# Shifted copies of a short convolution's input, each made in two pieces

**Trace summary.** One profiled execution on the slowest core, in us unless ns is written; L12 is line 12 of the kernel. 1 busy time (PEld: TensorE's weight loads), 2 busy tenths in 40 slices (PEclk: granted clock), 3 DMA queues, 4 the chain that ended last, 5 costly groups with the idle time before them and its releaser, 6 DMA issues.

```text
span 1574.1 us, 20464 instructions
## 1 busy us (share of the span) xinstructions
PE 1449.6 (92%) x7352; PEld 1217.0 (77%) x7352; DVE 1160.3 (74%) x857; ACT 963.7 (61%) x852; POOL 36.5 (2%) x85
## 2 busy tenths in 40 slices
PE   7918999999964799999999999999999999999997
PEld 5817999997853578878878878877887887887885
DVE  5745444444646588888888888888888888888887
ACT  5614433333552477677777767767767767776775
POOL 1020000000001100000000000000000000000000
PEclk9959999999986799999999999999999999999999
DMA  9134555554513299989989979989998998998993
GB/s 337 63 116 152 184 181 182 185 185 164 177 61 126 76 336 373 350 321 357 369 298 375 373 282 364 377 301 355 370 345 325 365 365 299 369 366 296 376 365 143
DMA packets 186978, 432.95 MB, mean 275 GB/s; under 512 B 8226, under 2 KB 10322, under 8 KB 186954
## 3 DMA queue, kind: packets, MB, share of 16 engines
q1 hardware_dynamic: 184906, 429.96, 75.6%
q0 software_dynamic: 576, 2.62, 0.5%
q10 hardware_dynamic: 1472, 0.04, 0.1%
HBM read 429.46 MB, written 1.05 MB: 273 GB/s over the span
## 4 chain that ended last, share of the span: by engine, by line
PE 84%; DVE 7%; ACT 2%; SPq 2%; DMA 2%; issue 2%; DVEq 0%; POOL 0%; ACTq 0%; POOLq 0%
PE ps L985 26%; PE ps L987 26%; PE ps L986 26%; DVE lo L294 3%; SPq L342 2%; DMA u_shift<-proj 2%; PE ps L1160 2%; ACT hi L289 1%; PE ps L1237 1%; PE ps L1235 1%; DVE x_sb L971 1%; DVE smax L781 0%; DVE xT_lo L704 0%; PE ps L1009 0%; SPq L341 0%
## 5 line engine op out<-in xcount | busy, mean ns | idle before, releaser
L294 DVE TENSOR_TENSOR lo<-raw,hi 128x2048 fp32r<-128x2048 f32 x406 | 923.2, 2289 | 261.7 <-ACT hi L289 261.5
L289 ACT CAST hi<-raw 128x2048 fp32r<-128x2048 f32 x406 | 774.7, 1915 | 327.9 <-PE ps L987 325.8
L985 PE MATMUL ps<-hi,xT_hi 128*128 128x512 f32 (+1 forms) x1120 | 442.5, 395 | 16.6 <-DVE lo L294 12.2
L987 PE MATMUL ps<-hi,xT_lo 128*128 128x512 f32 (+1 forms) x1120 | 435.0, 388 | 0.0
L986 PE MATMUL ps<-lo,xT_hi 128*128 128x512 f32 (+1 forms) x1120 | 434.2, 388 | 0.0
L985 PEld LDWEIGHTS ps<-hi,xT_hi 128*128 128x128 f32 x1120 | 211.4, 189 | 65.7 <-DVE lo L294 18.5
L987 PEld LDWEIGHTS ps<-hi,xT_lo 128*128 128x128 f32 x1120 | 211.1, 188 | 44.3
L986 PEld LDWEIGHTS ps<-lo,xT_hi 128*128 128x128 f32 x1120 | 211.7, 189 | 41.2
L985 PE MATMUL ps<-hi,hT_hi 128*128 128x512 f32 x560 | 222.6, 398 | 2.4 <-DVE hT_lo L847 2.4
L987 PE MATMUL ps<-hi,hT_lo 128*128 128x512 f32 x560 | 222.2, 397 | 0.0
L986 PE MATMUL ps<-lo,hT_hi 128*128 128x512 f32 x560 | 222.1, 397 | 0.0
(11 more groups left out here) (198 smaller groups left out, 843.8 us busy)
## 6 DMA issues: line engine op xcount, KB each, us to landing
raw<-in_moe_w_gate SPq DMA_DIRECT2D x114, 1024.0 KB, 7.2
raw<-in_moe_w_up SPq DMA_DIRECT2D x112, 1024.0 KB, 6.8
raw<-in_moe_w_down SPq DMA_DIRECT2D x112, 1024.0 KB, 6.2
raw<-in_w_in SPq DMA_DIRECT2D x18, 1024.0 KB, 5.2
raw<-in_dense_w_gate SPq DMA_DIRECT2D x14, 1024.0 KB, 5.1
raw<-in_dense_w_up SPq DMA_DIRECT2D x14, 1024.0 KB, 5.0
raw<-in_dense_w_down SPq DMA_DIRECT2D x14, 1024.0 KB, 4.8
raw<-in_w_out SPq DMA_DIRECT2D x8, 1024.0 KB, 5.0
```

The costliest lines, as they stand in the source:

```text
L289: act.copy(hi[s % SPLIT][:], raw[s % RAW][:]).then_inc(s_hi, 1)
L294: dve.tensor_tensor(lo[s % SPLIT][:], raw[s % RAW][:], hi[s % SPLIT][:].bitcast(F32), ALU.subtract).then_inc(s_lo, 1)
L985: pe.matmul(out_ap, a_hi, b_hi, start=start, stop=False, **kw)
L987: return pe.matmul(out_ap, a_lo, b_hi, start=False, stop=stop, **kw)
```

**Starting point.**

| | before |
|---|---|
| median of 3 runs | 1575.49 us (1574.25 to 1576.34) |
| span of the profiled execution | 1574.1 us |
| PE / DVE / ACT / POOL busy | 1449.6 / 1160.3 / 963.7 / 36.5 us |
| chain that ended last | PE 84%, DVE 7%, ACT 2%, SPq 2%, DMA 2%, issue 2% |
| of it, `SPq L342` and `DMA u_shift<-proj` | 2% and 2% |

**Reference program.**

```python
def causal_depthwise_conv(u, w):
    S = u.shape[1]
    up = jnp.pad(u, ((0, 0), (CONV_K - 1, 0), (0, 0)))
    y = w[0] * up[:, 0:S]
    for i in range(1, CONV_K):
        y = y + w[i] * up[:, i:i + S]
    return y

def hybrid_mixer(h, cos, sin, w_in, sinks, conv_w, head_norm_w, w_out):
    proj = h @ w_in
    ...
    attn = sliding_window_attention(q, k, v, sinks)
    gate_b = proj[..., V_END:CB_END]
    gate_c = proj[..., CB_END:CC_END]
    hc = proj[..., CC_END:]
    conv = gate_b * causal_depthwise_conv(gate_c * hc, conv_w)     # CONV_K = 3, width 512
    y = jnp.concatenate([attn, conv], axis=-1).reshape(B, S, N_MIX_HEADS, HEAD_DIM)
    y = rms_norm(y, head_norm_w.reshape(N_MIX_HEADS, HEAD_DIM)).reshape(B, S, MIX_WIDTH)
    return y @ w_out
```

**Change tried.** Each of the two big copies of a layer is issued in two pieces: the destination rows 16 to 127 (112 rows), and the destination rows s to 15 (15 rows for the shift by one, 14 for the shift by two). Source, destination and bytes are the same in sum. A layer then has six DMAs instead of four on `s_shift`, and the wait is for 96 instead of 64 a layer.

```diff
@@ -258,7 +258,7 @@
-            eng.wait_ge(s_shift, 64 * (l + 1))
+            eng.wait_ge(s_shift, 96 * (l + 1))
             eng.wait_ge(s_conv, 16 * (l + 1))
             eng.tensor_tensor(u2, u2, tap(0), ALU.mult)
@@ -338,7 +338,8 @@
                 for i, us in enumerate(u_shift):
                     s = i + 1
-                    sp.dma_start(us[s:P, :, :], proj[0:P - s, :, C0:H0]).then_inc(s_shift, 16)
+                    sp.dma_start(us[16:P, :, :], proj[16 - s:P - s, :, C0:H0]).then_inc(s_shift, 16)
+                    sp.dma_start(us[s:16, :, :], proj[0:16 - s, :, C0:H0]).then_inc(s_shift, 16)
                     sp.dma_start(us[0:s, 1, :], proj[P - s:P, 0, C0:H0]).then_inc(s_shift, 16)
```

**Forecast.** The prediction took the slow 127-row copy, for which DVE waits, to bound the kernel where the change acts. Each layer's wait shrinks by 20.5 us; two layers give 41: 1575.5 - 41 = 1534.5 us, range 1529 to 1545.

**Outcome.** Change in run time: -2.7%.

The changed kernel takes 1533.49 us (1532.34 to 1534.77), where the kernel before takes 1574.87 us beside it. The ratio of the runs is 0.9731 (not exactly the quotient of the two medians), with a 95% interval of 0.9717 to 0.9744, so it is 41 us faster. The profiled execution of after has a span of 1533.0 us, 41.1 us less than the 1574.1 us before.

What follows compares the result with a forecast made beforehand.

Steps and rivals of the forecast that it cites:

- the row count decides how many engines a copy uses: Shifted conv input copies, both mixer layers: 127 rows seem to use one engine at 25 GB/s; 112 rows divide by 16.
- strongest counter-case: Shifted conv input copies: 112-row piece stays on one engine, two more issues add 1 to 2 us each, 1578 us; slower 0.03.
- theory A: Follow-up supposition on the shift copies: engines used equal the largest number up to 16 dividing the rows; no chance given.
- the wait was all gain but for 3 us: DVE's wait before the convolution shrinks from 23.5 to about 3 us in each layer, by 20.5 us.
- the bound: Rest pieces before the convolution: if all stay on one engine, it carries 178 KB, 7.1 us, beside about 5 us of issues.
- all behind it moves forward unchanged: After the copies land: conv, head norm and all behind move forward unchanged, weight loads start earlier; two layers give 41 us.

**Why the prediction was right, and where its terms were off.**

**The main cause.** The old shift by one partition was a DMA of 127 rows, and the chip put all of its 508 KB on one DMA engine, which moves 25 GB/s: a DMA share of 0.07 of 16 engines, and SyncE's next issue held for 14.3 us. VectorE waited 23.5 us for it in each layer, on the chain that sets the end. A piece of 112 rows uses all 16 engines (share 0.94 to 1.02, 255 GB/s), the waits are 1.7 and 1.6 us, and the kernel is 41 us faster (ratio 0.9731). With the 127-row copy alone cut, the kernel took 1534.23 us, the whole gain; with the 126-row copy alone cut it took 1578.85 us against 1576.78, no gain.

**That the row count decides how many engines a copy uses, right.** The prediction took it from two windows: 25 GB/s for 127 rows, 244 GB/s for 126. Its strongest counter-case was that the split over engines does not follow from divisibility. The runs exclude it: with the cut one row lower, 113 rows instead of 112, one engine moved 25 GB/s again, VectorE waited 38.9 us, and the kernel took 1607.95 us. With 124 rows a share of 0.23, four engines, was busy, and it took 1555.93 us. Cutting by tokens, which halves each DMA but keeps 127 rows, gave 1573.66 us. So neither shorter DMAs nor more of them are the cause. In these cuts the row count and the first row of the piece change together, so a rule by the first row (16 good, 1, 4 and 15 bad) was another rival; the 126-row copy, which starts at row 2 and still had a share of 0.83, speaks against it. By theory A 112 rows give 16 engines, 126 give 14, 124 give 4 and 113 and 127 give 1, and the traces agree with each: shares of 0.94 to 1.02, 0.81 to 0.83, 0.23, 0.07 and 0.07 (14, 4 and 1 of 16 would be 0.88, 0.25 and 0.06). The runs show it for these five row counts and for no others. That 112 rows, because 16 divides them, would put 28 KB on each of 16 engines stood on no window of the kernel before: it was the author's estimate, and the windows of after bear it out, though the piece took 1.8 us and not 1.1.

**That the wait was all gain but for 3 us, right in kind, 1 us a layer too small.** The prediction put the landing 8 us after the first issue, on the bound that one engine moves 25 GB/s and carries both rest pieces, 7.1 us of work, beside 5 us of issues. It was 7.0 us, but not by that path. The trace of after, between the two 112-row pieces (length, busy PE, PEld, DVE, ACT, POOL, granted clock, DMA share, GB/s):

```profile
73.00:74.00 1.00, 0.99 (x9) 0.78 (x8) 0.52 (x2) 1.00 (x3) 0.00 (x0) 1.00 0.41 141
73.50:73.75 0.25, 0.25 (x4) 0.16 (x2) 0.00 (x0) 0.25 (x2) 0.00 (x0) 1.00 0.04 10
```

By the bound, the engine with the first rest piece would have 28 + 60 KB to move, 3.5 us at 25 GB/s, and would be busy until nearly 75 us. But at 73.5 us the share is 0.04, less than one engine: the rest piece was already through, so it was shared out too. With all engines busy each moved 16 GB/s, so a 112-row piece of 448 KB took 1.8 us and not 1.1. The chain of after runs through the issues, one behind the other: 4.2 us for the first five (69.89 to 74.10), and then 2.7 us from the sixth issue to its landing. With the 126-row copy left whole, one issue fewer, the convolution started 6.8 us after the first issue. That 7.0 us comes so near the bound of 7.1 is luck.

The lead at the convolution is 98.40 - 76.86 = 21.5 us in the first layer, and in the second, counted from each kernel's own first issue, (478.08 - 449.00) - (436.03 - 429.12) = 22.2 us: 43.7 us where 41 was forecast.

**That all behind it moves forward unchanged, wrong by 2.6 us.** Of the 21.5 us lead, the first copy of the next layer, SyncE's issue, keeps 449.00 - 429.12 = 19.9. The total lead at the second convolution, 42.05 us, is 41.1 at the end. TensorE's clock took the largest part. The chain of the kernel before, where the output projection starts:

```profile
117.26 0.48 PE ps L985
117.74 0.23 PE ps L986
117.97 0.24 PE ps L987
```

The same place in the chain of after:

```profile
95.73 0.77 PE ps L986
96.50 0.43 PE ps L987
96.93 0.43 PE ps L988
```

TensorE had been idle in both, for 34.3 us before and 12.4 us after, and the granted clock was 0.50 when it took up work (113.00 to 114.00 us before, 91.86 to 93.00 after). The windows in which the full clock came back, before and then after:

```profile
117.00:118.00 1.00, 0.78 (x4) 0.68 (x4) 1.00 (x4) 0.91 (x3) 0.00 (x0) 0.85 0.00 0
```

```profile
97.00:98.00 1.00, 1.00 (x5) 0.77 (x5) 1.00 (x2) 0.00 (x0) 0.00 (x0) 0.86 0.00 0
```

Before, that was about 4 us after TensorE took up work at 113.39 us, at the first matmuls of the projection (from 117.26 us). After, it was over 5 us after 91.86 us, and the projection had begun at 95.73 us, so some matmuls took 0.43 us instead of 0.23. The same happened behind the 4.12 us for which TensorE idles at the end of the projection, in both kernels: before, the clock was still full when the transposes began (1.00 from 143.40 to 144.40 us) and fell about 1 us later (0.60 in the next microsecond); after, it was at 0.50 from their start (122.60 to 123.60 us). The window with these transposes, before (length, busy PE, PEld, DVE, ACT, POOL, granted clock, DMA share, GB/s):

```profile
143.40:148.90 5.50, 5.46 (x34) 5.49 (x35) 1.90 (x5) 2.52 (x6) 0.00 (x0) 0.69 0.00 0
```

And after:

```profile
122.60:129.00 6.40, 6.38 (x34) 6.40 (x35) 1.76 (x5) 2.52 (x6) 0.00 (x0) 0.58 0.00 0
```

In the two timelines the 32 transposes take 6.37 us, where they took 5.44, at a mean clock of 0.58 instead of 0.69. The lead is 21.5 us at the start of the projection's own transposes (113.39 and 91.86), 20.8 at these (143.44 and 122.62) and 19.9 behind them, so the two places make 1.6 of the 1.7 us given back in the first layer. Of the 0.95 us lost after the second convolution, 0.4 go at the start of the projection in the same way (the lead at its third matmul is 497.48 - 455.79 = 41.7, and the granted clock was 0.91 from 496 to 497 us before and 0.67 from 455 to 456 us after); the rest was not followed. The two errors, 2.7 us too little gain at the waits and 2.6 us given back, cancel. It is luck that 1534.5 us came out so near 1533.49.

**Why the old wait was longer than bytes over rate.** 508 KB at 25 GB/s are nearly 21 us, and the 36 KB that one of 14 engines gets of the second copy (504 KB over 14, an estimate; its share was 0.83) 1.5 more, 22 us; but the convolution started 28.9 us after the first issue. About 3 us of the missing 7 are contention: three 1 MB weight loads were issued behind the copies from 86.5 us on and kept most engines busy (a share of 0.93 to 1.05 from 90 to 96 us). With those loads held back until the copies had landed, the waits fell from 23.5 and 23.75 to 20.6 and 20.5 us and the kernel took 1570.03 us. A slow start is another part: nothing moved for the first 1.4 us, and in the three 1 us windows from 70.5 us the rate was 10, 14 and 12 GB/s. These 36 KB were through 4 us after the issue, where 25 GB/s make 1.5 us, so about 2.5 us went there, by this estimate; why the copy was slow at first stays open. One to two us were not split further.

**What to carry to other kernels.**

A shift by one partition makes 127 rows, and here the row count of the DMA decided how many engines it used, 1 for 127 rows and 16 for 112 (shares of 0.07 and 0.94 to 1.02): look at its window for a DMA share of 0.06 to 0.07 (one engine of 16) and a held issue behind it (14.3 us here). Cut the copy as here, 112 rows in the big piece, a multiple of 16, and the 15 left in a small DMA of its own, and count the extra completions in the wait. Other multiples of 16 were not run; look at the share of the big piece. Do not cut the free dimension for this (it gave 3 us of the 41), nor just anywhere: two copies of 113 rows made the kernel 31 us slower, and 126 rows needed no cut at all. Each of the six DMAs of after took SyncE 0.7 to 1.0 us to issue.

**What the runs showed of the hardware.**

- One engine moved 25 GB/s (127 and 113 rows), but with 14 to 16 engines busy in copies from SBUF to SBUF the sum was 244 to 256 GB/s, 16 to 18 GB/s for each. With four engines busy it was 14 GB/s for each in a stretch where the compute engines worked (56 GB/s at a share of 0.23).
- A DMA was slowed by those issued behind it on the same queue: with the weight loads held back, the waits for the old copies were 20.6 and 20.5 us instead of 23.5 and 23.75.
- A shorter idle stretch of TensorE (12.4 instead of 34.3 us ahead of the projection) did not give a better clock at the restart: it was 0.50 both times. The full clock came over 5 us into the work (after 97 us, work from 91.86) instead of about 4 (after 117 us, work from 113.39), and with the same effect behind the projection 1.6 us of the first layer's lead were lost again.
